# Row maxima of the second block's attention heads taken from one product of the split operands instead of all

### Which function is being tuned?

```python
def _sdpa(q, k, v, scale):
    s = jnp.einsum('bhgqd,bhkd->bhgqk', q, k).astype(jnp.float32) * scale
    p = jax.nn.softmax(s, axis=-1).astype(v.dtype)
    return jnp.einsum('bhgqk,bhkd->bhgqd', p, v)
...
        o_lat = []
        for (q, k, v), (qc, kc, vc), s in zip(lat, cxt, scales):
            k_all = jnp.concatenate([k, kc], axis=2)
            v_all = jnp.concatenate([v, vc], axis=2)
            o_lat.append(_latent_attention(q, k_all, v_all, s))
...
        if not last:
            o_ctx = [_sdpa(qc, kc, vc, s) for (qc, kc, vc), s in zip(cxt, scales)]
```

### Which lines change?

The first scores, those that only feed the row maxima, use one product per head: the rounded parts alone for the latent heads, the stacked product alone for the grouped-query heads, and for the differential heads the same single product as before. The turned scores keep all their products.

```diff
-        def head_products(n, shifted):
+        def head_products(n):
             kind = KINDS[n][0]
             q, k, row = head_operands(n)
-            more = row + 1 if shifted else row
             if kind == "mla":
-                return [(q[0][0:more], k[0][0:more]), (q[0][0:96], k[1][0:96]), (q[1][0:96], k[0][0:96])]
+                return [(q[0][0:row + 1], k[0][0:row + 1]), (q[0][0:96], k[1][0:96]), (q[1][0:96], k[0][0:96])]
             if kind == "gqa":
-                return [(q[0], k[0]), (q[1][0:more], k[1][0:more])]
-            return [(q[0][0:more], k[0][0:more])]
+                return [(q[0], k[0]), (q[1][0:row + 1], k[1][0:row + 1])]
+            return [(q[0][0:row + 1], k[0][0:row + 1])]
+
+        def head_leading(n):
+            q, k, row = head_operands(n)
+            return (q[0], k[0]) if KINDS[n][0] == "gqa" else (q[0][0:row], k[0][0:row])
...
         def scores_pe(pe, l, n, u):
...
-            products = head_products(n, False)
+            q, k = head_leading(n)
             for c0 in range(0, kn, SEQ):
                 cn = min(SEQ, kn - c0)
-                for j, (q, k) in enumerate(products):
-                    mm = pe.matmul(ps[:, 2 * (u % 2) + c0 // SEQ, 0:cn], q[:, q0:q0 + P], k[:, k0 + c0:k0 + c0 + cn],
-                                   start=(j == 0), stop=(j == len(products) - 1))
+                mm = pe.matmul(ps[:, 2 * (u % 2) + c0 // SEQ, 0:cn], q[:, q0:q0 + P], k[:, k0 + c0:k0 + c0 + cn],
+                               start=True, stop=True)
             mm.then_inc(*scored.on("heads", l, g))
...
         def turned_scores_pe(pe, l, n, j):
-            products = head_products(n, True)
+            products = head_products(n)
```

### What does the profiler show before the change?

How to read it: one execution, slowest core, us unless ns; L and a number is a source line. 1 busy time by engine, 2 the same in 40 slices (tenths; PEclk the granted TensorE clock), 3 DMA queues, 4 the chain that set the end, 5 groups by cost and what they waited for, 6 DMA issues and landing times. The chain is left out here.

```text
span 3650.7 us, 33525 instructions
## 1 busy us (share of the span) xinstructions
PE 3383.9 (93%) x12414; PEld 2117.5 (58%) x12414; DVE 1362.9 (37%) x1961; ACT 888.3 (24%) x1558; POOL 660.9 (18%) x406
## 2 busy tenths in 40 slices
PE   7899999999899999899999789999989999789997
PEld 3344454444444444455665568888874666458886
DVE  2246348283201010407567561111142556741113
ACT  2020031110101010203356442222221245532222
POOL 0100020000000000101224222222210023334442
PEclk9999999999799999899999899999999999899999
DMA  4114315351688888411111001111111101112221
GB/s 156 57 46 184 138 35 200 123 197 70 228 321 329 320 324 317 150 46 35 22 29 46 35 35 58 69 68 58 59 45 70 42 16 38 34 65 96 92 92 58
DMA packets 68407, 402.15 MB, mean 110 GB/s; under 512 B 8736, under 2 KB 10144, under 8 KB 26320
## 3 DMA queue, kind: packets, MB, share of 16 engines
q1 hardware_dynamic: 58752, 364.16, 28.3%
q0 software_dynamic: 9552, 36.64, 2.7%
HBM read 369.04 MB, written 16.25 MB: 106 GB/s over the span
## 5 line engine op out<-in xcount | busy, mean ns | idle before, releaser
L1643 PE MATMUL ps<-arena_round 128*128 128x512 f32 (+1 forms) x1584 | 540.9, 354 | 0.0
L1968 POOL TENSOR_TENSOR arena_round<-ring,arena_round 128x1024 fp32r<-128x1024 f32 x148 | 357.2, 2414 | 743.7 <-ACT arena_round L1782 743.7
L646 PE MATMUL ps<-h,ring 128*128 128x512 f32 (+1 forms) x1152 | 429.2, 535 | 4.3 <-DVE mods L805 3.2
L1642 PE MATMUL ps<-h_round,arena_round 128*128 128x512 f32 (+1 forms) x1056 | 378.5, 358 | 13.5 <-DVE arena_round L580 13.3
L2116 PE MATMUL ps<-ring,arena 128*128 128x512 f32 x736 | 331.5, 600 | 13.6 <-DMA ring<-in_stream 11.2
L646 PEld LDWEIGHTS ps<-h,ring 128*128 128x128 f32 x1152 | 219.8, 191 | 213.9 <-issue 205.2
L1644 PE MATMUL ps<-h_round,arena_round 128*128 128x512 f32 (+1 forms) x1056 | 335.2, 359 | 0.0
L1643 PEld LDWEIGHTS ps<-arena_round 128*128 128x128 f32 x1584 | 298.3, 188 | 44.4
L1642 PE MATMUL ps<-arena_round 128*128 128x512 f32 x720 | 258.7, 359 | 21.8 <-DVE h L519 18.3
L1197 PE MATMUL ps<-work,arena 128*128 128x512 f32 (+1 forms) x560 | 269.7, 569 | 5.3 <-ACT work L1250 5.1
L1183 PE MATMUL ps<-arena_round 128*128 128x512 f32 (+2 forms) x504 | 245.7, 561 | 6.3 <-ACT arena_round L1225 6.3
(11 more groups left out here) (295 smaller groups left out, 4169.0 us busy)
## 6 DMA issues: line engine op xcount, KB each, us to landing
ring<-in_stream SPq DMA_DIRECT2D x324, 1024.0 KB, 4.8
y_rows<-arena POOLq DMA_DIRECT2D x23, 512.0 KB, 7.9
arena<-arena SPq DMA_DIRECT2D x72, 96.0 KB, 2.2
arena<-arena SPq DMA_DIRECT2D x24, 192.0 KB, 3.0
x<-in_xT SPq DMA_DIRECT2D x4, 512.0 KB, 6.5
h_rows<-arena POOLq DMA_DIRECT2D x4, 512.0 KB, 3.6
arena<-in_trig POOLq DMA_DIRECT2D x2, 1024.0 KB, 5.7
arena<-arena SPq DMA_DIRECT2D x16, 128.0 KB, 2.4
```

Source lines behind the costliest of these rows:

```text
L646: mm = pe.matmul(ps[:, banks[pi], 0:cn], w, rhs(k, c0, cn), start=(k == 0), stop=(k == K - 1))
L1642: pe.matmul(ps[:, banks[pi], 0:cn], wh, high[:, c0:c0 + cn], start=start, stop=False)
L1643: pe.matmul(ps[:, banks[pi], 0:cn], wh, low[:, c0:c0 + cn], start=False, stop=False)
L1968: nc.gpsimd.tensor_tensor(w_low[:, s, :], ring[:, c % RING, a:a + HALF * P], w_high[:, s, :].bitcast(F32), ALU.subtract).then_inc(low_spli ...
```

### What were the times without the change?

| What | Value |
|---|---|
| Time, median of three runs | 3657.96 us |
| The profiled execution's own time | 3652.61 us |
| Its span | 3650.7 us |
| Mean granted TensorE clock | 0.962 |
| TensorE (PE) busy | 3383.9 us, 93% |
| VectorE (DVE) busy | 1362.9 us, 37% |
| ScalarE (ACT) busy | 888.3 us, 24% |
| GpSimd (POOL) busy | 660.9 us, 18% |
| First scores, L1162 | 648 matmuls, 162.6 us |
| Turned scores, L1183 | 504 matmuls, 245.7 us |
| Values, L1197 | 560 instructions, 269.7 us |
| Row maxima, L1265 | 200 reductions, 167.6 us |

### Faster or slower?

Run time went down by 1.5%.

The changed kernel takes 3603.67 us (median of four runs, 3597.08 to 3605.55), the kernel before 3656.68 us in the same comparison. The ratio is 0.9854 with a 95% interval of 0.9838 to 0.987, a gain of 53 us (47.5 to 59 by the interval). The profiled execution took 3603.91 us, its span is 3602.1 us against 3650.7.

What follows compares the result with a forecast made beforehand. The prediction took TensorE to bound the attention heads: 48 us for removed columns, less some 4 us in the heads 0 and about 4 us of new idle time, a net gain of 40 us, gave 3618 us, range 3606 to 3634.

Steps and rivals of the forecast that it cites:

- TensorE is the bound: Second block's attention heads: TensorE busy 19.2 (grouped) and 18.7 us (differential) in 20 us stretches, VectorE 15.0 and 17.3.
- the price at full clock: First scores of latent and grouped heads: 106,496 removed columns at 0.45 ns each, 48 us, all on TensorE's path.
- one price for every stage: Latent and grouped heads of both layers: the same 0.45 ns per removed column throughout, together 48 us.
- 4 us lost in head 0: Head 0 of each layer, without other heads' work: VectorE's reduction (mean 848 ns) becomes the pace; some 4 of 6 us lost.
- the deduction of 4 us for new idle time: Latent and grouped heads: VectorE nears the path, grouped heads idle 1.3 instead of 0.8 us in 20, about 4 us lost.
- The rival: Head stages: new gaps lower the granted clock, half clock through 150 us more, some 3693 us; slower by over 0.3%: 0.02.

### Why the prediction missed

**What carried the gain.** The main cause of the 53 us (3656.68 to 3603.67) is that 288 of the 648 matmuls that computed scores only for the row maxima are gone from TensorE, which has almost no slack in these heads: the heads became 49.9 us shorter, 0.17 us per matmul, each latent head by 2.55 to 3.7 us, each grouped head by 1.45 to 1.7, and the differential heads, which lost no matmul, by under 0.1. The change to the latent heads alone gave 24.9 us by heads (the kernel took 3632.99 us, and the kernel before 3654.63 beside it) and left the grouped heads at 14.24 and 11.24 us. The remaining 3 us between 49.9 and 53 are within the interval of the ratio (47.5 to 59 us): executions reached this stage at times 9 us apart (1739.8 to 1748.6 us) before anything differed.

**Right: TensorE is the bound, and the price at full clock.** The prediction put 106,496 removed columns at 0.45 ns each. A removed pair of 512 and 256 columns cost 0.345 us at full clock in a latent head, that is 0.45 ns per column. As a rule by columns it holds only for wide matmuls. With the additional products kept but cut to half or a quarter of their columns, a matmul still took 0.11 us, and the kernel 3646.15 and 3645.78 us. The Trainium skill, page "TensorE: Matmul & The Clock Gate", section "LDWEIGHTS (loading the stationary operand)", gives a load's time as its columns over 1.2 GHz, an estimate of 107 ns for the 128 columns here. At full clock the trace agrees, as the loads of the short matmuls start 0.11 us apart, though no run here took the weight load away; at half clock they start 0.21 us apart, twice that figure.

**Wrong: one price for every stage.** The sum took the 0.45 ns per column, read in heads at full clock, for all heads, and came to 48 us of TensorE's work. Its busy time fell by 54.0 us. The largest part of the difference is head 0 of each layer, which has no other head's work beside it and runs at a mean granted clock of 0.54: four additional matmuls cost 1.28 us there (a unit passed every 2.19 us before and after 0.91 in the changed kernel) against 0.69 us at full clock, and the two heads 0 lost 9.6 us of work where the sum had 6. The rest is half clock at the start of each head 1 and some 0.02 us more per pair in the grouped heads.

**Right in size, incomplete in cause: 4 us lost in head 0.** The prediction said that there VectorE's reduction would become the pace and 4 us would be lost. TensorE's idle time in the two heads 0 did rise by 4.0 us (5.12 to 9.15), so that they gained 5.5 us of the 9.6. But the loss is at the start and not in the pace of the reductions. VectorE does other work and three memsets (2.31 us) before its first reduction, so the first transpose of maxima came 4.42 us after the first score both before and after, and the first two units gained nothing: TensorE's wait for that reduction grew from 1.08 to 3.48 us in layer 0 and from 1.07 to 2.80 in layer 1. The prediction did not name this, and that its 4 us came out is in part luck. That VectorE is on the path in the shortened head 0 is shown by further reductions put there: two of 0.96 us made each head 0 1.7 us longer.

**Wrong: the deduction of 4 us for new idle time.** The prediction read 0.8 us idle in 20 in the grouped heads and 1.3 in the differential ones, and took the difference as what a shorter step does. Idle time in a stretch of fixed length is not idle time per head, and 0.45 us in 20 over the 336 us of the latent and grouped heads would be 7.6 us, not 4. Measured was nothing: TensorE idled 12.3 us in heads 1 to 19 of both layers before, and 12.3 us after. VectorE does not set the pace there: 46 us of further reductions, added to the changed kernel, left the full-clock heads of layer 1 at 11.21 and 9.76 us, and cost 7.6 us in the whole kernel by the spans (3609.7 against 3602.1), most of it in the heads without a companion and in stretches of low clock.

**The sum.** Forecast were 48 less 8, or 40 us; the heads show 54.0 less 4.0 and 0.1, or 49.9. About 6 us of the miss are the price, most of it at half clock, and 4 us the idle time that did not come. With the measured terms the sum would have been 3608 us, inside the stated range. That the time fell 2.3 us below the range of 3606 to 3634 took some scatter besides: the kernel before measured 1.3 us less in the comparison than in the median that the sum started from, and the kernel gained 3 us more than its heads. The medians scatter by several microseconds, and the range left little room for that on the side of the larger gain.

**The rival.** The prediction's way to a slower kernel, a fall of the granted clock, did not come in the changed kernel: its heads stood at half clock for 30.6 us, against 37.5 before. With the narrow matmuls the clock did suffer: at a quarter of the width head 1 of the last layer took 19.28 us against 16.92 before, half clock lasting 13.9 us into the head instead of 6.9, and of the 18 us which the full-clock heads promised only 8 arrived.

### What carries over to other kernels?

Where an engine is busy without gaps and its partner has slack in every period, price removed work by the distance between starts in the timeline, stage by stage at the clock that each stage has. Take a loss off only where a row shows the wait that will grow, and count idle time per period of the pipeline, not per stretch of fixed length. At the start of a stage, look for what the partner engine still does before its first piece of the new work. Remove whole matmuls rather than narrow them: under some 256 columns, with a weight load each, 0.11 us stayed. A quantity that cancels later, as a softmax shift does, needs only the accuracy that keeps the exponentials in range, and can be computed from the leading product of split operands; that is arithmetic, and no run here tried how far off the shift may be.

### What was not expected of the hardware?

Additional matmuls of 256 and 128 columns and those of 128 and 64 cost the same 0.11 us each, against 0.17 on average for 512 and 256. The floor follows the clock: weight loads started 0.11 us apart at full clock and 0.21 us apart at half. The half clock lasted 6.9 us into head 1 of layer 1 at full width, 7.0 at half and 13.9 at quarter width, in kernels that differ only in the width of matmuls, although TensorE's row shows it busy for 19.23 of the 19.28 us of that head at quarter width; a difference of several microseconds in a kernel's time can come from that alone. Its cause stays open.
